# A routed-expert layer: expert weights in eleven 2 MB buffers instead of eight, with the second down unit fetched out of turn

### What does this kernel compute?

```python
h = h + (sigmoid(g_a) * attn + sigmoid(g_r) * rec) @ W_out
h = h + moe_ffn(rms_norm(h), ...)        # top-4 of 32 experts, 256 tokens, D = D_FF = 1024, float32
...
hdn = xb @ w_up[e] + b_up[e]             # (tokens x 1024) @ (1024 x 2048)
x_glu = jnp.minimum(hdn[:, :D_FF], SWIGLU_LIMIT)
x_lin = jnp.clip(hdn[:, D_FF:], -SWIGLU_LIMIT, SWIGLU_LIMIT)
act = x_glu * jax.nn.sigmoid(SWIGLU_ALPHA * x_glu) * (x_lin + 1.0)
return act @ w_down[e] + b_down[e]       # (tokens x 1024) @ (1024 x 1024)
```

### What does the change do?

Three more buffers of 2 MB are laid in `work`, over tiles of the mixer, and `work` grows from 16,800 to 20,640 elements a partition. Experts of even number use six buffers of the ring; those of odd number use two buffers in `work`, two in the ring and a third one in `work`, and share the buffer of unit 5 with the even ones. So 11 units are fetched ahead of the first expert's end. From there SyncE fetches units 0 to 4 of expert e+2 as those of expert e are used, and then unit 5 of expert e+1 when unit 5 of expert e is used. The expert part's small tiles move to the end of `work` and over parts of the constants, ScalarE's queue fetches the small tables during the mixer, the bias takes four row groups of 32, and one product is written in place.

```diff
+        first = [ring_unit(c) for c in range(UNITS_E)]
+        second = [spare_unit(0), spare_unit(1), ring_unit(6), ring_unit(7), spare_unit(2), first[5]]
+        UNITS_AT = (first, second)
...
-            def expert_loads(it, i):
+            def fetch(e, c, par):
+
+                spe.dma_start(UNITS_AT[par][c], w_exp[e, c, :, :]).then_inc(unit_loaded[par][c], 16)
+
+            for c in range(UNITS_E):
+                spe.wait_ge(weights_used, M0 - SLOTS + SPAN * (c + 1))
+                fetch(0, c, 0)
+            spe.wait_ge(proj_done, len(jobs))
+            spe.wait_ge(attn_ready, NU)
+            for c in range(2):
+                fetch(1, c, 1)
+            for c in range(2, 4):
+                spe.wait_ge(weights_used, M0 - SLOTS + SPAN * (5 + c))
+                fetch(1, c, 1)
+            spe.wait_ge(xn2_ready, TT)
+            fetch(1, 4, 1)
+
+            def follow(used, e, u, c):
+
+
+                spe.wait_ge(weights_used, used + (PER_EXPERT * u + SPAN * (c + 1)))
+                fetch(e, c, u % 2)
+
+            with spe.Fori(0, GROUPS - 1) as it:
                 for u in range(UNROLL):
-                    for c in range(UNITS_E):
-                        m = u * PER_EXPERT + SPAN * c
-                        s = (M0 + m) % SLOTS
-
-                        spe.wait_ge(weights_used, it * (UNROLL * PER_EXPERT) + (M0 + m - SLOTS + SPAN))
-                        spe.dma_start(ring[:, s:s + SPAN, :].rearrange("p s n -> p (s n)"), w_exp[i * UNROLL + u, c, :, :])\
-                           .then_inc(slot_loaded[s], 16)
-
-            with spe.Fori(0, GROUPS) as it:
-                expert_loads(it, it)
+                    for c in range(5):
+                        follow(it * (UNROLL * PER_EXPERT) + M0, it * UNROLL + (u + 2), u, c)
+                    follow(it * (UNROLL * PER_EXPERT) + M0, it * UNROLL + (u + 1), u, 5)
+            for u in range(UNROLL - 1):
+                n = E - UNROLL + u
+                if u < 2:
+                    for c in range(5):
+                        follow((E - UNROLL) * PER_EXPERT + M0, n + 2, u, c)
+                follow((E - UNROLL) * PER_EXPERT + M0, n + 1, u, 5)
...
-        @block.gpsimd
-        def _(pool):
...
+            def moe_loads(job):
...
+                if job == ("ga", 0):
+                    act.wait_ge(attn_ready, NU)
+                    act.dma_start(gffn, norm_ffn_g[0:1, :].broadcast_to([P, D])).then_inc(moe_in, 16)
...
             for job in jobs:
                 read(job)
+                moe_loads(job)
...
-                    dve.wait_ge(moe_in, 16 * 6)
+                    dve.wait_ge(moe_in, 16 * 11)
```

More of the change, by code:

```diff
@@ L111, in constants @@
     n = np.arange(NCOL)
-    b[:2 * E, slice(*CB["pick"])] = (n[None, :] % E == np.arange(2 * E)[:, None] % E)
+    b[:, slice(*CB["pick"])] = (n[None, :] % E == np.arange(P)[:, None] % E)
     b[:, slice(*CB["block_base"])] = CAP * (n // E)
@@ L168, in layer @@
         small = sb("small", [P, 160])
-        WORK = 16800
+        WORK = 20640
+        SPARE = 32
         work = sb("work", [P, WORK])
@@ L216, in layer @@
         ta = view(4 * SEQ, rg_at + 2 * (T + 3) + 10 * T).rearrange("p (k t) -> p k t", k=4)
[L219 to L249, removed]
-        sqx = xn2
-        sqf = view(TT * D, hT_at).rearrange("p (i d) -> p i d", i=TT)
@@ L252, in layer @@
-        flag_i = sb("flag_i", [1, 1], I32)
+        UNIT = SPAN * SLOT
+        LATE = SPARE + 3 * UNIT
+        xn2 = view(TT * D, LATE).rearrange("p (i d) -> p i d", i=TT)
+        hT = view(KT * SEQ, LATE + 2048).rearrange("p (i k t) -> p i k t", i=TT, k=KT)
+        hg = view(512, LATE + 2048)
+        hl = view(512, LATE + 2560)
+        sg = view(512, LATE + 3072)
+        actT = view(512, LATE + 3584).rearrange("p (j t) -> p j t", j=4)
+        xeT = view(2 * KT * P, LATE + 4096).rearrange("p (b k t) -> p b k t", b=2, k=KT)
@@ new lines, in layer @@
+        upper = view(P, LATE + 4096 + KT * P - P)
+        bup = view(512, LATE + 6144)
+        y = view(512, LATE + 6656)
+        gpickT = view(2 * TT * P, LATE + 7168).rearrange("p (b i t) -> p b i t", b=2, i=TT)
+        wr = view(KT * E, LATE + 7168).rearrange("p (k e) -> p k e", k=KT)
+        selm = view(TT * E, LATE + 7424).rearrange("p (i e) -> p i e", i=TT)
+        tmp = view(6 * E, LATE + 7488).rearrange("p (k e) -> p k e", k=6)
+        pick = view(TT * P, LATE + 7680).rearrange("p (i u t) -> p i u t", i=TT, u=2)
@@ new lines, in layer @@
+        gpick = view(TT * P, LATE + 7936).rearrange("p (i t) -> p i t", i=TT)
+        lg = view(TT * E, LATE + 7936).rearrange("p (i e) -> p i e", i=TT)
+        brt = view(E, LATE + 8000)
+        block_base = view(NCOL, LATE + 8032)
+        sel = view(2 * CAP, LATE + 8192).rearrange("p (b t) -> p b t", b=2)
+        assert LATE + 8320 <= WORK
+        gffn = view(D, SPARE + 2 * UNIT)
+        gfin = xn2[:, 0, :]
+        sqx = xn2
+        sqf = view(TT * D, LATE + 2048).rearrange("p (i d) -> p i d", i=TT)
@@ new lines, in layer, with ring_unit @@
+        late_ca = CA["mask"][0]
+        posm = ca[:, late_ca:late_ca + TT * NCOL].rearrange("p (i n) -> p i n", i=TT)
+        gate = ca[:, late_ca + 264:late_ca + 264 + TT * NCOL].rearrange("p (i n) -> p i n", i=TT)
+        slot_id = ca[:, late_ca + 528:late_ca + 656]
+        pick_e = ca[:, late_ca + 656:late_ca + 656 + NCOL]
+        flag_i = sb("flag_i", [1, 1], I32)
+        def ring_unit(j):
+            s = (M0 + SPAN * j) % SLOTS
+            return ring[:, s:s + SPAN, :].rearrange("p s n -> p (s n)")
@@ L254, in layer, with spare_unit @@
+        def spare_unit(j):
+            return view(UNIT, SPARE + UNIT * j)
+        first = [ring_unit(c) for c in range(UNITS_E)]
+        second = [spare_unit(0), spare_unit(1), ring_unit(6), ring_unit(7), spare_unit(2), first[5]]
+        UNITS_AT = (first, second)
         ident = ca[:, slice(*CA["ident"])]
@@ L259, in layer @@
         sinT = ca[NOPE:QD, slice(*CA["sin"])]
[L260 to L263, removed]
         def v(name, i):
@@ L303, in layer @@
         slot_loaded = [sem(f"slot_loaded{s}") for s in range(SLOTS)]
+        unit_loaded = [[sem(f"unit{c}_{par}_loaded") for c in range(UNITS_E)] for par in range(2)]
+        unit_loaded[1][5] = unit_loaded[0][5]
         weights_used = sem("weights_used")
@@ L424, in _ @@
                     with spe.Fori(0, GROUPS) as i:
-                        expert_loads(j * GROUPS + i, i)
+                        for u in range(UNROLL):
+                            used = (j * GROUPS + i) * (UNROLL * PER_EXPERT) + (M0 - 2 * PER_EXPERT)
+                            for c in range(5):
+                                follow(used, i * UNROLL + u, u, c)
+                            follow(used + PER_EXPERT, i * UNROLL + u, u, 5)
+                spe.wait_ge(gather_done, BLOCKS * E + 2)
+            spe.wait_ge(gather_done, E + 2)
+            spe.dma_start(gfin, norm_final_g.rearrange("(a d) -> a d", a=1).broadcast_to([P, D])).then_inc(gfin_in, 16)
             for i in range(TT):
@@ L768, in up_bias @@
                     c, b = q % 2, q // 2
-                    nc.tensor.matmul(ps[CAP * c:CAP * c + CAP, b, :], sel[E * b:E * b + E, par, :],
-                                     bup[E * b:E * b + E, 512 * c:512 * c + 512], start=True, stop=False)
+                    nc.tensor.matmul(ps[CAP * c:CAP * c + CAP, b, :], sel[E * q:E * q + E, par, :],
+                                     bup[E * q:E * q + E, :], start=True, stop=False)
             def scatter(u, i, it):
@@ L799, in experts, with loaded @@
                     n = it * UNROLL + u
[L800 to L806, removed]
+                    par = u % 2
+                    def loaded(c):
+                        if c < 5:
+                            pe.wait_ge(unit_loaded[par][c], it * (16 * UNROLL // 2) + 16 * (u // 2 + 1))
+                        else:
+                            pe.wait_ge(unit_loaded[par][c], it * (16 * UNROLL) + 16 * (u + 1))
+                        return UNITS_AT[par][c].rearrange("p (s n) -> p s n", s=SPAN)
                     for k in range(KT):
@@ L810, in experts @@
                         if k % SPAN == 0:
-                            s = loaded(w0 + k)
+                            wu = loaded(k // SPAN)
                         for q in range(4):
@@ L814, in experts @@
                             ins = nc.tensor.matmul(ps[CAP * c:CAP * c + CAP, b, :], xeT[:, u // 2, k, CAP * (u % 2):CAP * (u % 2) + CAP],
-                                                   ring[:, s + k % SPAN, 512 * q:512 * q + 512], start=False, stop=(k == KT - 1))
+                                                   wu[:, k % SPAN, 512 * q:512 * q + 512], start=False, stop=(k == KT - 1))
                         if k % SPAN == SPAN - 1:
@@ L830, in experts @@
                     for j in range(4):
-                        ins = nc.tensor.transpose(ps[:, 4, P * j:P * j + P], act_h[:, P * j:P * j + P], ident)
```

(39 more changed lines are left out.)

### What does the profiler show before the change?

One profiled execution on the slowest core, in us unless ns is written; L12 is line 12 of the kernel. 1 busy time (PEld: TensorE's weight loads), 2 busy tenths in 40 slices (PEclk: granted clock), 3 DMA queues, 4 the chain that ended last, 5 costly groups with the idle time before them and its releaser, 6 DMA issues.

```text
span 1224.3 us, 13871 instructions
## 1 busy us (share of the span) xinstructions
PE 1159.3 (95%) x5574; PEld 534.0 (44%) x5574; DVE 311.8 (25%) x612; ACT 200.7 (16%) x408; POOL 5.4 (0%) x13
## 2 busy tenths in 40 slices
PE   7999999998999999999999999999999999999996
PEld 5767788855333333333333333333333333333332
DVE  4456530114122221211112212222121111221113
ACT  2256720002011101100011101100101110010002
POOL 0000001000000000000000000000000000000000
PEclk9999999998999999999999999999999999999999
DMA  9743425424999999999999999999999999999994
GB/s 377 291 168 111 165 81 185 180 94 183 422 429 428 428 428 428 428 428 428 428 428 429 429 429 428 429 429 428 430 428 429 428 428 428 429 428 428 429 428 185
DMA packets 34905, 441.92 MB, mean 361 GB/s; under 512 B 4080, under 2 KB 4096, under 8 KB 6592
## 3 DMA queue, kind: packets, MB, share of 16 engines
q1 hardware_dynamic: 33696, 438.61, 85.6%
q0 software_dynamic: 608, 1.86, 0.5%
q10 hardware_dynamic: 576, 1.11, 0.2%
HBM read 440.52 MB, written 1.05 MB: 361 GB/s over the span
## 4 chain that ended last, share of the span: by engine, by line
PE 65%; DMA 32%; DVE 2%; ACT 1%; issue 0%; ACTq 0%; SPq 0%; DVEq 0%
DMA ring<-in_w_exp_dram 31%; PE ps L814 21%; PE ps L845 12%; PE ps L492 9%; PE ps L757 4%; PE ps L777 4%; PE ps L664 2%; PE ps L727 2%; PE ps L769 2%; PE ps L688 1%; PE ps L831 1%; PE ps L608 1%; PE ps L548 1%; PE ps L763 1%; PE ps L514 1%; PE ps L628 1%
## 5 line engine op out<-in xcount | busy, mean ns | idle before, releaser
L814 PE MATMUL ps<-ring,work 128*64 128x512 f32 x2048 | 461.7, 596 | 42.6 <-DMA ring<-in_w_exp_dram 42.6
L814 PEld LDWEIGHTS ps<-ring,work 128*64 128x64 f32 x2048 | 141.2, 137 | 353.8 <-issue 264.6
L845 PE MATMUL ps<-ring,work 128*64 128x512 f32 x1024 | 226.8, 595 | 0.0
L1402 DVE TENSOR_TENSOR X<-ps,X 128x1024 f32<-128x1024 f32 x64 | 78.4, 1225 | 370.3 <-PE ps L777 370.3
L492 PE MATMUL ps<-work,ring 128*128 128x256 f32 (+2 forms) x576 | 130.7, 384 | 0.0
L845 PEld LDWEIGHTS ps<-ring,work 128*64 128x64 f32 x1024 | 70.8, 137 | 133.2 <-issue 133.2
L492 PEld LDWEIGHTS ps<-work,ring 128*128 128x128 f32 (+1 forms) x576 | 106.7, 188 | 18.9 <-issue 1.2
L1416 DVE TENSOR_SCALAR work<-ps 128x512 f32<-128x512 f32 x32 | 22.1, 692 | 347.5 <-PE ps L814 347.5
L1040 ACT ACTIVATE work<-work 128x512 f32<-128x512 f32 x32 | 20.2, 630 | 525.2 <-DVE work L1416 525.2
L757 PEld LDWEIGHTS ps<-work 128*128 128x128 f32 x544 | 64.7, 195 | 26.6 <-issue 26.6
L777 PE MATMUL ps<-work 64*128 64x512 f32 x256 | 72.3, 641 | 0.0
(11 more groups left out here) (213 smaller groups left out, 574.3 us busy)
## 6 DMA issues: line engine op xcount, KB each, us to landing
ring<-in_w_exp_dram SPq DMA_DIRECT2D x192, 2048.0 KB, 33.0
ring<-in_w_mix_dram SPq DMA_DIRECT2D x29, 1024.0 KB, 6.9
ring<-in_w_mix_dram SPq DMA_DIRECT2D x2, 576.0 KB, 18.2
X<-in_x_dram SPq DMA_DIRECT2D x2, 512.0 KB, 18.2
ring<-in_w_mix_dram SPq DMA_DIRECT2D x4, 256.0 KB, 20.5
out_dram<-X SPq DMA_DIRECT2D x2, 512.0 KB, 2.6
ring<-in_w_mix_dram SPq DMA_DIRECT2D x1, 640.0 KB, 11.8
work<-in_xT_dram SPq DMA_DIRECT2D x2, 272.0 KB, 4.2
```

What stands on the lines that cost most here:

```text
L814: ins = nc.tensor.matmul(ps[CAP * c:CAP * c + CAP, b, :], xeT[:, u // 2, k, CAP * (u % 2):CAP * (u % 2) + CAP], ring[:, s + k % SPAN, 512 ...
L845: ins = nc.tensor.matmul(ps[CAP * c:CAP * c + CAP, 5, :], actT[:, j, CAP * g:CAP * g + CAP], wv[:, k, 512 * c:512 * c + 512], start=(f == ...
L1402: V.tensor_tensor(xi, ps[:, 6:8, :], xi, ALU.add).then_inc(scat_added, 1)
```

### How fast was the old version?

| what | us |
|---|---|
| time, median of 3 runs (1225.55 to 1226.98) | 1226.82 |
| the profiled execution, its own time | 1226.06 |
| its span | 1224.3 |
| TensorE busy | 1159.3 |
| VectorE busy | 311.8 |
| ScalarE busy | 200.7 |
| one expert unit of 2,048 KB, median from issue to landing (192 issues) | 33.0 |
| chain that ended last: TensorE, DMA | 65%, 32% |

### Faster or slower?

Run time went up by 0.6%.

The changed kernel takes 1234.51 us (median of four executions, 1233.77 to 1237.48) against 1226.49 us of the kernel before: 1.006 of it, 95% interval 1.0044 to 1.0076. It is slower by some 8 us, though three units of 2 MB more are fetched ahead of the experts. The profiled execution has a span of 1232.0 us, against 1224.3 us before.

The account below looks back on a forecast made before the run. The weight stream binds the expert part until unit 5 of expert 30 lands at 1187.2 us; then TensorE's 3.5 and 27.1 us end the experts at 1217.8 instead of 1212.7, 5.1 us later: 1231.9 us, between 1228 and 1235.

Parts of the forecast that it names:

- the stream binds in the middle: Expert part, 600 to 1000 us: the weight stream binds, DMA busy 1.01 of the time at 428 GB/s, TensorE 372.7 of 400 us.
- three units fetched early are worth 3 x 4.9 = 14.7 us: Ahead of the experts: three more units fetched into idle DMA time leave 181 to follow instead of 184, worth 14.7 us.
- a unit fetched out of turn lands out of turn: End of the stream: unit 5 of expert 30 comes behind units 0 to 4 of expert 31, as the 180th unit.
- the last expert is then TensorE's alone, to the end: After unit 5 of expert 30, TensorE is bound by itself: 3.5 us, then 27.1 us for the last expert, to 1217.8.
- when the stream arrives: End of the experts: the 180th unit of the stream lands at 1187.2 us, as in the kernel before.
- The forecast of 5.1 us more: End of the experts: 1217.8 instead of 1212.7 us, 5.1 us later, with the end behind it unchanged.
- the range: Whole kernel: 1231.9 us predicted, between 1228 and 1235; chance of slower by over 0.2% 0.76.
- the moved table loads, the bias in four row groups and the product in place don't matter: Loads on ScalarE's queue, new bias layout and product in place lie in time that is not the limit; given nothing.
- The strongest rival, 1212 us: TensorE is not held at unit 5, the early fetch reaches the end: 1226.8 - 14.7 = 1212 us; faster by over 0.2%: 0.13.

### Why was the prediction right, and where it was short?

**The main cause.** The change is slower because it fetches unit 5 of an expert behind units 0 to 4 of the next one, into the one buffer that both share. Late in the run the weight stream is the limit (428 GB/s, 29.4 us for an expert's six units, where TensorE needs 27.1 us). TensorE then stands at unit 5 with the next five units already in the buffers, and when the last such wait ends it has that unit and a whole expert to do, 30.7 us, where 15.7 us came behind the last wait before. With the same eleven buffers filled and used in turn the kernel took 1218.0 us, and with the changed order and a program of the same length 1237.1 us: the order costs 19.1 us between these medians (17.4 when each is set against the kernel before timed beside it). The early fetch gives most of its own value: with the three units fetched only after the first unit was used, the kernel took 1245.5 us, 10.9 us more than the changed one (9.8 by the same comparison). More is taken than is given, and 1234.5 us stand against 1226.5.

**That the stream binds in the middle, and that its rate doesn't change: right.** The DMA moved 429 GB/s from 600 to 1000 us after the change and 428 before. The Trainium skill, "DMA: Bandwidth & Descriptors", section Bandwidth, has 425 GB/s for a load of 16 MB issued from GpSimd with one core at work; the loads of 2 MB queued by SyncE here agree with it within 1%.

**That three units fetched early are worth 3 x 4.9 = 14.7 us: right in kind, somewhat high.** With the three units fetched late, the kernel took 10.9 us more between the medians (9.8 when each is set against the kernel before timed beside it). In the traces the unit that is waited for last was there 14.1 us later, 12.4 without the 1.7 us by which that execution starts its experts later. In the changed kernel the stream has a hole soon after it starts again (below), which takes some 1.4 us back.

**That a unit fetched out of turn lands out of turn: right.** SyncE issued it behind five others, and it came behind them: in the changed trace all of TensorE's waits for expert weights are for unit 5. The Trainium skill, "DMA: Bandwidth & Descriptors", section Queues, rings and completion order, says that each DMA engine takes the descriptors of a ring in their order; this trace agrees, with waits of up to 2.2 us, for that unit only, 29.4 us apart.

**That the last expert is then TensorE's alone, to the end: right.** 27.0 us measured for expert 31, 27.1 forecast, and behind the experts come 11.5 us, against 11.6 before.

**The step that was too small: when the stream arrives.** The prediction took the 180th unit of the stream to land at 1187.2 us, as if the changed kernel reached the experts at the same time; it was there for TensorE at 1189.8. Of these 2.6 us, 1.1 are a later restart of the stream: SyncE issues the first load behind the gap at 302.36 us instead of 301.24, as the first expert starts 1.5 us later (298.55 against 297.09). By 23 us into the execution the changed kernel's matmuls are already 1.03 us behind, and TensorE's granted clock over the first 60 us is 0.97 there and 1.00 in the kernel before. The first gather adds 0.4 us, 5.69 us against 5.27, at a granted clock of 0.73 and 0.83 in the window from 290 to 300 us. That the change itself makes the experts start later is not shown: in the traces of the four other kernels with the changed kernel's mixer the first expert starts between 296.5 and 301.1 us. The rest of the 2.6 us is a hole in the stream; the window is shown for the changed kernel and then for the one before:

```profile
324.00:328.00 4.00, 4.00 (x20) 1.29 (x18) 0.00 (x0) 0.60 (x1) 0.00 (x0) 1.00 0.81 283
```

```profile
324.00:328.00 4.00, 4.00 (x20) 1.31 (x18) 0.00 (x0) 0.60 (x1) 0.00 (x0) 1.00 1.04 446
```

At 283 GB/s, 4 us lose (428 - 283) x 4 / 428 = 1.4 us of stream, about what is left. The hole comes again at this place with the loops written out (315 GB/s over 4 us) and with only the last expert in turn (266), and weaker with all buffers in turn (393). It is missing where the three units were fetched late, so that three loads more stood in the queue there (428). Why the kernel before has none is open. The forecast of 5.1 us more became 7.7 us in the spans and 8.0 between the medians, and the time lies only 0.5 us inside the upper end of the range.

**That the moved table loads, the bias in four row groups and the product in place don't matter: no run speaks against it.** All three are in the kernel with eleven buffers in turn, and that one is 9.6 us faster than the kernel before timed beside it (1227.66 us). None of them was tried alone, so a small cost isn't excluded.

**The strongest rival, 1212 us, has a true core.** It said that TensorE isn't held at unit 5. Where the order was put in turn, the kernel took 1218.0 us. For that its expert loops had to be written out, and by two traces such a longer program costs 4.2 us of the difference. The gain is there to be had; the order of the fetches decides whether it reaches the end.

### What carries over to other kernels?

Where the stream is the limit, don't look only at the number of buffers: the time from issue to landing, divided by the time of one transfer, estimates how many of them have a load under way, and the others hold what can't be used yet. More loads under way did not make this stream faster (428 or 429 GB/s with 5.2, 6.7 or 9.5 units in the queue); what counted was how much was fetched ahead of the experts, and the work left behind the last wait. Fetch in the order of use; a unit that is needed early and fetched late makes all that lies behind it in the buffers idle stock, and what lies there when the last wait ends is work that nothing hides. To price an order of fetches, take the last wait that the stream ends, and add all that the computing engine has still to do behind it.

### What did the runs show of the hardware that was not expected?

In two traces a longer program slowed the stream of weights. With the expert loops written out and the changed order, the instruction queue moved 0.72 MB instead of 0.26 MB; from 400 to 1200 us it moved 0.48 MB, where in the changed kernel it moved nothing. At 428 GB/s 0.46 MB are 1.1 us, but between the two traces TensorE's last wait moved by 4.2 us, counted from the first expert. Most of that comes in three steps of some 1.4 us (two are seen in the kernel with the buffers in turn, which is as long), and the traces of the four kernels with loops have none. Between the medians the price isn't seen: 7.8 us over the kernel before timed beside it, against 8.0 for the changed kernel. That these loads hold up some of the DMA engines on which a unit waits is an explanation that was not tried.

TensorE's clock falls behind some of the new waits, as it didn't behind the shorter ones before (0.7 and 1.2 us). A window of the changed kernel behind one wait of 2.18 us:

```profile
1131.10:1134.80 3.70, 3.69 (x10) 1.11 (x12) 0.00 (x0) 0.00 (x0) 0.00 (x0) 0.57 1.01 430
```

The granted clock is 0.57 there, most of it at the lower level of 1.2 GHz, and the 16 matmuls of unit 5 take 5.35 us instead of 3.65. Behind waits that were as long (2.16 us at 1101.74, 2.13 at 1189.79) they still take 3.65. The Trainium skill, "TensorE: Matmul & The Clock Gate", Part 1, says that the clock has these two levels, 1.2 and 2.4 GHz, and follows how busy TensorE has been; the lower clock behind such a wait agrees with that. Where another wait follows, the fall costs nothing: the next wait shrinks to 0.47 us. Behind the last wait it costs its 1.7 us in full, as in the trace of the kernel with the late fetch, whose last unit 5 takes from 1203.87 to 1209.21 us.
